# Hymba layer on eight cores: piece 1 loaded in quarters, finer waits, and a new order of the calls from the first load to y

## The chip, the cores and the metric

The kernel runs on eight NeuronCores of one Trainium2 chip. Each core has its own TensorE (PE), VectorE (DVE), ScalarE (ACT), GpSimd (POOL) and a sync engine (SP) that here only issues DMAs. The metric is the device time of the slowest core, in microseconds. Cores 0 to 3 are one die, cores 4 to 7 the other.

## What is computed

One decoder layer over 2048 positions of width 1024, in float32. Cut to what matters:

```python
xn = rms_norm(x, norm_mix)
proj = xn @ w_in            # q_a, k_a, v_a, c_h, c_b, c_c, q_m
attn = sliding_window_attention(rms(q_a), rms(k_a), v_a, sinks)   # window 128, 8 heads, 2 kv heads
conv = c_b * conv_w3(c_c * c_h)                                   # causal, width 3
mem_out = cross_attention(rms(q_m), rms_norm(mem, norm_mem) @ w_mem_kv)  # 256 memory rows
y = x + concat(rms(attn), rms(conv), rms(mem_out)) @ w_out
out = y + (silu(rms(y) @ w_gate) * (rms(y) @ w_up)) @ w_down      # hidden 2816
```

## The kernel before

Each core computes 256 positions, two tiles of 128 rows: x1 and x2. It also loads the tile before them, x0 (`halo_rows`), for the keys and the convolution, and all 256 rows of `mem` (m0, m1). All weights come from HBM in 46 **pieces** of 128 x 2048 floats (1 MB), into four slots of `weights_raw`. To multiply in float32 precision, ACT rounds a piece to `weights_high` (`high(i)`, line 784) and DVE takes the rest, `weights_low` = raw - high (`low(i)`, line 1098). Every product is three matmuls: high by high (line 154), one high by low and one low by high (155, 156).

Pieces 0 and 1 are those columns of w_in that give memory queries, keys and values (`project_a`). They are rounded in quarters (`high_chunk`, line 793, and `low_chunk`, line 1103); piece 0 is also loaded in quarters, piece 1 in one DMA. Pieces 2 and 3 are the queries (`project_q`), 4 and 5 the memory's keys and values (`project_mem`), 6 to 8 the convolution (`conv_channels`), 9 to 12 w_out, 13 onward the FFN.

A tile of x is turned by PE against an identity, in two halves of four transposes (`turn_x`, line 387: "x1a" is the first half of x1). Of each half, DVE multiplies the bank by the gains (`gain_turned`, line 1115, into the scratch `mem_kv`), ACT rounds that to `x_high` (`high_turned`, line 799), and DVE takes `x_low` (`low_turned`, line 1122). `warm_up(n)` issues n matmuls on a tile of ones whose result nobody reads; WARM_UP = 7, 1, 2 gives their numbers. The profile counts each of them as two instructions.

Later come: `scores(j, k)` (533), `maxima`, `exps`, `invert` and `scale_probs` for the softmax of twelve units j (ACT and DVE), `turn_probs(j)` (544), `take_pT(j)` (ACT), `window_values` (558), `memory_values` (571), `mean_squares` (585, sums for the norm of a group), `out_conv`, `out_attn` and `out_mem` (products with w_out), `add` (1269, the scaled product onto y) and `turn_y` (387 again). POOL refines every reciprocal root by one Newton step (`refine`, lines 161 to 164), scales the keys (`norm_heads`, 1448), and puts the sinks back (`reset_sinks`, 1464), without which `exps(4)` cannot start.

There is no scheduler. Each engine carries out its calls in the order in which the program writes them, and waits on semaphores: the order of the lines is the order of the work. PE's products for one tile go to one bank of PSUM (`bank_uses` says which uses follow each other on each of the eight banks); a use waits until the one before it in its bank has been read. Each `load(i)` waits until piece i - 4 is split.

The order at the start, on PE:

```python
pe.wait_ge(s.consts_set, 1)
warm_up(WARM_UP[0])
pe.wait_ge(s.ident_in, 16)
turn_x(1)                        # warm_up(1) between its halves
warm_up(WARM_UP[2])
project_a(0, 1, range(0, 2))     # piece 0, tile x1, quarters 0 and 1
turn_x(2)
project_a(0, 1, range(2, 4))
project_a(0, 2)
turn_x(0)
project_a(1, 1)
```

Of the kernel before, what the change touches and what calls it, by code (L numbers as in the profile page):

```python
# [19 lines left out]
T = TOK // P  # L20
# [4 lines left out]
MT = MEM // P  # L25
# [220 lines left out]
def build(nc, d, out):  # L246
    with ExitStack() as ctx:
# [13 lines left out]
        s.first_in = [sem(f"first_chunk{c}_in") for c in range(4)]  # L261
# [22 lines left out]
        TURNED = ["x1a", "x2a", "x1b", "x2b"] + [f"{tile}{half}" for tile in ("x0", "m0", "m1") for half in "ab"]  # L284
# [33 lines left out]
        def raw_count(i):  # L318

            return 16 * (i // RAW_SLOTS + (1 if i % RAW_SLOTS else 0))  # L320
# [10 lines left out]
        with nc.Block() as block:  # L331
            @block.sync
            def _(sp):
# [14 lines left out]
                def load_first(c):  # L348
                    part = slice(c * CHUNK, (c + 1) * CHUNK)
                    sp.dma_start(m.raw[:, 0, part], d["pieces"][0][:, part]).then_inc(s.first_in[c], 16)  # L350
# [12 lines left out]
                for i in range(MT):  # L363
                    sp.dma_start(m.mem[:, i, :], d["mem"][i]).then_inc(s.mem_in[i], 16)
                for i in range(3, 6):
                    load(i)
# [11 lines left out]
            def _(pe):  # L378
# [11 lines left out]
                def turn_x(slot):  # L390
                    rows = m.halo[:, :] if slot == 0 else m.y[:, slot - 1, :]
                    for b in range(2):
                        if slot == 1:
                            if b == 1:
                                warm_up(WARM_UP[1])
                            pe.wait_ge(s.first_x_in[b], 16)
                        elif b == 0:
                            pe.wait_ge(s.x_in[slot], 16)
                        use = U[f"x{slot}{'ab'[b]}"]
                        use.wait_free(pe)  # L400
                        turn(use, 4 * b, rows)
# [8 lines left out]
                def project_a(i, slot, parts=range(4)):  # L410
# [3 lines left out]
                    if i == 0 and parts[0] == 0:  # L414
                        use.wait_free(pe)
                    for c in parts:
                        if slot == 1:
# [4 lines left out]
                        at = slice(c * BANK + cols.start, c * BANK + cols.stop)  # L422
                        done = three_passes(pe, use[:, 0:cols.stop - cols.start], m.xh[:, 4 * i + c, own(slot)], m.xl[:, 4 * i + c, own(slot)],
                                            weights(m.wh, i)[:, at], weights(m.wl, i)[:, at],
                                            i == 0 and c == 0, i == 1 and c == 3)
                    if i == 1:
                        done.then_inc(use.filled, 1)
                    elif slot == 0:
                        done.then_inc(s.piece_used, 1)
# [243 lines left out]

                pe.wait_ge(s.consts_set, 1)
                warm_up(WARM_UP[0])
                pe.wait_ge(s.ident_in, 16)
                turn_x(1)
                warm_up(WARM_UP[2])
                project_a(0, 1, range(0, 2))
                turn_x(2)  # L680
                project_a(0, 1, range(2, 4))
                project_a(0, 2)
                turn_x(0)
                project_a(1, 1)
                project_a(1, 2)
                for i in A_PIECES:
                    project_a(i, 0)
# [885 lines left out]
```

## Time and profile before

| | us |
|---|---|
| median of 3 runs | 314.73 (313.89 to 315.25) |
| the profiled execution's own time | 314.56 |
| its span, on the slowest core (core 1) | 312.5 |
| spans of the eight cores | 310.2 to 312.5 |
| PE busy in the span of core 1 | 300.9 (96%) |
| DVE busy, ACT busy, POOL busy | 194.3, 169.5, 22.9 |

The span is the time from a core's first to its last instruction; 2.1 us of the execution's own time lie outside it. PE's busy time counts a matmul as long as it is in the array, so neighbours overlap: where a matmul follows the next without a gap, the distance between their starts is the true price.

### The profile page before, as it was taken

What the parts mean: (1) busy time and instruction counts of PE and PEld (TensorE: products, weight loads), DVE (VectorE), ACT (ScalarE), POOL (GpSimd) and SP (SyncE); (2) the same over time, 40 slices, a digit from 0 to 9 for tenths busy, and PEclk for the clock granted to TensorE, in tenths of its full rate; (3) what the DMA queues carried; (4) which work ended last, traced back from release to release, by engine and by line L of the source; (5) the groups of instructions that cost most, each with busy time, mean ns of one, the idle gap of its engine ahead of it and who ended that gap; (6) DMA issues with size and microseconds to landing.
All of it is one profiled execution on the core that took longest, in us unless ns stands there. A gap on an engine that the chain in (4) does not pass through costs nothing.

```text
span 312.5 us, 4882 instructions; the slowest of 8 cores (310.2 to 312.5 us)
## 1 busy us (share of the span) xinstructions
PE 300.9 (96%) x1993; PEld 268.0 (86%) x1993; DVE 194.3 (62%) x248; ACT 169.5 (54%) x260; POOL 22.9 (7%) x67
## 2 busy tenths in 40 slices
PE   5699999999999999999999999999999999999995
PEld 4588888799666878999999989898989999898984
DVE  0594795789876868849555454638284655545443
ACT  1387787997989948657253353433433524335300
POOL 0001133020152030000000000000000000000000
PEclk9789999999999999999999999999999999999999
DMA  5999995324043370383837355454445463640003
GB/s 145 241 316 356 336 332 180 126 101 159 10 149 124 136 263 8 134 271 110 291 138 265 139 185 220 151 214 172 167 173 201 153 253 136 251 154 0 0 2 134
DMA packets 8950, 53.89 MB, mean 172 GB/s; under 512 B 1120, under 2 KB 1248, under 8 KB 3040
## 3 DMA queue, kind: packets, MB, share of 16 engines
q1 hardware_dynamic: 8928, 53.58, 49.4%
q8 instruction: 16, 0.26, 0.3%
q14 instruction: 6, 0.05, 0.0%
HBM read 52.52 MB, written 1.05 MB: 171 GB/s over the span
## 4 chain that ended last, share of the span: by engine, by line
PE 89%; DMA 3%; DVE 3%; ACT 2%; SPq 1%; POOL 1%; issue 1%; DVEq 0%
PE bank L154 28%; PE bank L155 27%; PE bank L156 27%; DMA x_then_y<-in_x 3%; PE bank L387 2%; PE bank L533 1%; PE bank L544 1%; POOL log_conv L162 1%; ACT probs L900 1%; PE bank L571 1%; PE bank L558 1%; DVE conv_sum L1231 1%; DVE probs L1188 1%; SPq L350 1%; DVE x_then_y L1269 0%
## 5 line engine op out<-in xcount | busy, mean ns | idle before, releaser
L1098 DVE TENSOR_TENSOR weights_low<-weights_raw,weights_high 128x2048 fp32r<-128x2048 f32 x44 | 100.7, 2291 | 39.7 <-ACT weights_high L784 39.7
L784 ACT ACTIVATE weights_high<-weights_raw 128x2048 fp32r<-128x2048 f32 x44 | 83.8, 1911 | 76.0 <-PE bank L156 76.0
L154 PE MATMUL bank<-y_high,weights_high 128*128 128x256 f32 x352 | 99.2, 282 | 0.0
L156 PE MATMUL bank<-y_high,weights_low 128*128 128x256 f32 x352 | 98.9, 281 | 0.0
L155 PE MATMUL bank<-y_low,weights_high 128*128 128x256 f32 x352 | 98.9, 281 | 0.0
L154 PEld LDWEIGHTS bank<-y_high,weights_high 128*128 128x128 f32 x352 | 66.3, 188 | 0.7 <-issue 0.3
L155 PEld LDWEIGHTS bank<-y_low,weights_high 128*128 128x128 f32 x352 | 66.3, 188 | 0.4
L156 PEld LDWEIGHTS bank<-y_high,weights_low 128*128 128x128 f32 x352 | 66.3, 188 | 0.0
L155 PE MATMUL bank<-weights_low,hid_high 128*128 128x512 f32 x88 | 34.8, 395 | 0.0
L156 PE MATMUL bank<-weights_high,hid_low 128*128 128x512 f32 x88 | 34.8, 395 | 0.0
L154 PE MATMUL bank<-weights_high,hid_high 128*128 128x512 f32 x88 | 34.8, 395 | 0.0
L1299 DVE TENSOR_TENSOR silu_gate<-bank,rstd_row 128x512 f32<-128x512 f32 x11 | 7.6, 691 | 40.5 <-PE bank L156 38.0
L156 PEld LDWEIGHTS bank<-weights_high,hid_low 128*128 128x128 f32 x88 | 16.5, 187 | 4.1
L154 PEld LDWEIGHTS bank<-weights_high,hid_high 128*128 128x128 f32 x88 | 16.5, 188 | 3.6
L155 PEld LDWEIGHTS bank<-weights_low,hid_high 128*128 128x128 f32 x88 | 16.5, 187 | 3.5
L154 PE MATMUL bank<-weights_high,x_high 128*128 128x512 f32 (+1 forms) x40 | 16.2, 406 | 0.0
L155 PE MATMUL bank<-weights_low,x_high 128*128 128x512 f32 (+1 forms) x40 | 15.6, 389 | 0.0
L156 PE MATMUL bank<-weights_high,x_low 128*128 128x512 f32 (+1 forms) x40 | 15.5, 388 | 0.0
L954 ACT ACTIVATE silu_gate<-silu_gate 128x512 f32<-128x512 f32 x11 | 7.0, 633 | 15.5 <-DVE silu_gate L1299 15.5
L154 PE MATMUL bank<-x_high,weights_high 128*128 128x258 f32 (+1 forms) x48 | 13.8, 287 | 0.0
L154 PE MATMUL bank<-weights_high,mix_high 128*128 128x512 f32 x32 | 13.6, 424 | 0.1
L155 PE MATMUL bank<-x_low,weights_high 128*128 128x258 f32 (+1 forms) x48 | 13.5, 282 | 0.0
(203 smaller groups left out, 412.6 us busy)
## 6 DMA issues: line engine op xcount, KB each, us to landing
weights_raw<-in_pieces SPq DMA_DIRECT2D x45, 1024.0 KB, 6.0
mask<-in_masks SPq DMA_DIRECT2D x1, 1536.0 KB, 18.0
weights_raw<-in_pieces SPq DMA_DIRECT2D x4, 256.0 KB, 6.5
mem_rows<-in_mem SPq DMA_DIRECT2D x2, 512.0 KB, 17.6
out<-x_then_y SPq DMA_DIRECT2D x4, 256.0 KB, 2.3
x_then_y<-in_x SPq DMA_DIRECT2D x2, 256.0 KB, 6.0
x_then_y<-in_x SPq DMA_DIRECT2D x1, 512.0 KB, 10.2
halo_rows<-in_x SPq DMA_DIRECT2D x1, 512.0 KB, 13.6
```

Source lines behind the costliest of these rows:

```text
L154: pe.matmul(out, sh, mh, start=start, stop=False)
L155: pe.matmul(out, sh, ml, start=False, stop=False)
L156: return pe.matmul(out, sl, mh, start=False, stop=stop)
L162: steps.then_wait(pool.tensor_tensor(t, t, v4, ALU.mult))
L350: sp.dma_start(m.raw[:, 0, part], d["pieces"][0][:, part]).then_inc(s.first_in[c], 16)
L387: last = pe.transpose(use[:, c * P:(c + 1) * P], of[:, (at + c) * P:(at + c + 1) * P], m.ident[:, :])
L533: done = pe.matmul(use[:, n * KEYS:(n + 1) * KEYS], q, keys, start=True, stop=True)
L544: last = pe.transpose(use[:, (2 * b + n) * P:(2 * b + n + 1) * P], m.pr[:, unit_slots(u) + n, b * P:(b + 1) * P], m.ident[:, :])
L784: act.activation(weights(m.wh, i), m.raw[:, i % RAW_SLOTS, :], ACT.Copy).then_inc(s.high_ready, 1)
L954: act.activation(m.sg[:, :, :], m.sg[:, :, :], ACT.Silu).then_inc(s.silu_ready, 1)
L1098: dve.tensor_tensor(weights(m.wl, i), m.raw[:, i % RAW_SLOTS, :], weights(m.wh, i), ALU.subtract).then_inc(s.low_ready, 1)
L1299: dve.tensor_tensor(m.sg[:, :, :], by_token(use[:, :]), row(), ALU.mult).then_inc(use.emptied, 1)
```

## The change

Piece 1 is loaded in quarters as well, each with a semaphore of its own, and its quarters stand in a new place among the loads of x and mem. `project_a` becomes one call for each quarter; it issues high by high first, waits for the low half of x only ahead of the second matmul and for the low half of the weights only ahead of the third. The halves of a tile of x are turned by calls of their own. And all calls of all engines from the first load up to y stand in a new order. What is computed stays the same, and the loops of the FFN are untouched. The core of the diff:

```diff
-                load_first(0)
                 load_first_x(1)
-                for c in range(1, 4):
-                    load_first(c)
+                load_chunk(0, 0)
+                load_chunk(0, 1)
+                load_chunk(0, 2)
+                load_chunk(0, 3)
                 load_x(2)
-                load(1)
                 load_x(0)
+                load_chunk(1, 0)
+                load_mem(0)
+                load_chunk(1, 1)
+                load_chunk(1, 2)
+                load_chunk(1, 3)
                 load(2)
...
-                        if slot == 1:
-                            pe.wait_ge(s.low_ready, 4 * i + c + 1)
-                        if c == 0:
-                            pe.wait_ge(s.turned_low, turned(f"x{slot}{'ab'[i]}"))
...
+                    pe.wait_ge(s.high_ready, 4 * i + c + 1)
+                    pe.wait_ge(s.turned_high, turned(name))
+                    pe.matmul(out, sh, mh, start=(i == 0 and c == 0), stop=False)
+                    pe.wait_ge(s.turned_low, turned(name))
+                    pe.matmul(out, sl, mh, start=False, stop=False)
+                    pe.wait_ge(s.low_ready, 4 * i + c + 1)
+                    done = pe.matmul(out, sh, ml, start=False, stop=(i == 1 and c == 3))
...
+                turn_x(2, 1)
+                turn_x(0, 0)
+                turn_x(0, 1)
+                project_a(0, 2, 0)
...
                 conv_channels("b1", B_PIECE, 1, own_toks)
-                scores(8, 9)
                 window_values(0)
-                mean_squares("conv", (4,), MEAN_C, range(T))
                 turn_probs(4)
                 turn_probs(5)
-                scores(10, 11)
+                scores(8, 9)
+                mean_squares("conv", (4,), MEAN_C, range(T))
                 out_conv(0, 0)
+                mean_squares("attn0", (0,), MEAN_A, (0,))
+                out_conv(1, 0)
                 turn_probs(6)
-                out_conv(1, 0)
                 out_conv(0, 1)
                 turn_probs(7)
-                turn_probs(8)
                 out_conv(1, 1)
                 window_values(1)
-                mean_squares("attn0", (0,), MEAN_A, (0,))
-                turn_probs(9)
+                scores(10, 11)
+                turn_probs(8)
```

The first place that matters is PE's queue at its very start. `ones` is the tile of the warm-up, `x_then_y` holds x1 and x2. Before:

```order
L382 MATMUL bank<-ones 128x128 x7
L387 MATMUL bank<-ident,x_then_y 128x128 x4
L382 MATMUL bank<-ones 128x128
L387 MATMUL bank<-ident,x_then_y 128x128 x4
L382 MATMUL bank<-ones 128x128 x2
L154 MATMUL bank<-weights_high,x_high 128x512
L155 MATMUL bank<-weights_low,x_high 128x512
L156 MATMUL bank<-weights_high,x_low 128x512
```

Now:

```order
L395 MATMUL bank<-ident,x_then_y 128x128 x4
L390 MATMUL bank<-ones 128x128 x7
L395 MATMUL bank<-ident,x_then_y 128x128 x4
L390 MATMUL bank<-ones 128x128 x3
L428 MATMUL bank<-weights_high,x_high 128x512
L430 MATMUL bank<-weights_high,x_low 128x512
L432 MATMUL bank<-weights_low,x_high 128x512
```

The seven warm-up matmuls have moved from ahead of the first half of x1 to between its two halves, and the single one has joined the two behind it.

The second place is DVE's queue at the start, up to the first `x_low` of tile x2. The 128x512 `mem_kv` rows are the gains, the 128x512 `weights_low` rows the quarters. Before:

```order
L1115 TENSOR_TENSOR mem_kv<-bank,cols 128x512
L1103 TENSOR_TENSOR weights_low<-weights_raw,weights_high 128x512
L1122 TENSOR_TENSOR x_low<-mem_kv,x_high 128x4x128
L1103 TENSOR_TENSOR weights_low<-weights_raw,weights_high 128x512 x3
L1115 TENSOR_TENSOR mem_kv<-bank,cols 128x512 x2
L1122 TENSOR_TENSOR x_low<-mem_kv,x_high 128x4x128 x2
```

Now:

```order
L1143 TENSOR_TENSOR mem_kv<-bank,cols 128x512
L1150 TENSOR_TENSOR x_low<-mem_kv,x_high 128x4x128
L1143 TENSOR_TENSOR mem_kv<-bank,cols 128x512
L1131 TENSOR_TENSOR weights_low<-weights_raw,weights_high 128x512 x4
L1150 TENSOR_TENSOR x_low<-mem_kv,x_high 128x4x128
L1143 TENSOR_TENSOR mem_kv<-bank,cols 128x512
L1150 TENSOR_TENSOR x_low<-mem_kv,x_high 128x4x128
```

The gains of x1b have moved ahead of all four quarters of piece 0, so the quarters now stand behind the turning of x1b.

The third place is DVE's queue in the middle of the attention, from `low(8)` on. Before:

```order
L1098 TENSOR_TENSOR weights_low<-weights_raw,weights_high 128x2048
L1209 RECIPROCAL row_rcp<-row_sum 128x2 x2
L1217 TENSOR_TENSOR conv_c<-bank,rstd_sq_row 128x258
L1220 TENSOR_TENSOR conv_u<-bank,conv_c 128x258
L1217 TENSOR_TENSOR conv_c<-bank,rstd_sq_row 128x258
L1220 TENSOR_TENSOR conv_u<-bank,conv_c 128x258
```

Now, from `low(8)` to the next piece, `low(9)`:

```order
L1126 TENSOR_TENSOR weights_low<-weights_raw,weights_high 128x2048
L1158 TENSOR_REDUCE sum_sq_km<-mem_k_sq 128x8
L1155 TENSOR_SCALAR mean_sq_km<-sum_sq_km 128x8
L1231 RECIPROCAL row_rcp<-row_sum 128x2
L1210 SCALAR_TENSOR_TENSOR probs<-bank,rstd_q,mask 128x256 x2
L1215 TENSOR_REDUCE row_max<-probs 128x2
L1216 SCALAR_TENSOR_TENSOR neg_max<-row_max,neg_sink 128x2
L1239 TENSOR_TENSOR conv_c<-bank,rstd_sq_row 128x258
L1242 TENSOR_TENSOR conv_u<-bank,conv_c 128x258
L1126 TENSOR_TENSOR weights_low<-weights_raw,weights_high 128x2048
```

The sums of the memory keys' squares (`sum_sq_km`) stood ahead of `low(8)` and now follow it; `low(9)` stood 23 rows behind `low(8)` and now stands nine rows behind it, right after the first channel's `conv_c` and `conv_u`.

## Rows read from the trace of the kernel before

**Rows 1.** Spans and mean granted TensorE clock of three cores

```profile
core 1: 312.5 us, clock 0.989
core 3: 312.3 us, clock 1.000
core 6: 310.3 us, clock 0.995
```

**Rows 2.** Core 1, chain of waits, 14 to 24 us: start, us, what

```profile
4.44 10.20 DMA x_then_y<-in_x
...
16.56 0.43 PE bank L155
...
20.85 0.24 PE bank L154
...
21.55 0.87 PE bank L387 x8
```

**Rows 3.** Core 1, who PE waited for: us in total, times, longest

```profile
PE bank L387 <- DMA x_then_y<-in_x: 5.6, 3, 2.8
...
PE bank L585 <- POOL mix_sq L1456: 0.7, 1, 0.7
PE bank L533 <- ACT probs L900: 0.5, 1, 0.5
PE bank L387 <- DVE x_then_y L1269: 0.5, 1, 0.5
```

**Rows 4.** Core 1, busy: PE, PEld, DVE, ACT, POOL; clock, DMA share, GB/s

```profile
10.00:20.00 10.00, 8.06 (x31) 6.45 (x31) 6.37 (x11) 5.22 (x11) 0.00 (x0) 0.74 1.02 272
60.00:110.00 50.00, 48.70 (x334) 39.93 (x333) 42.19 (x87) 45.89 (x111) 9.53 (x23) 1.00 0.29 106
```

**Rows 5.** Core 1, PE in order of time: start, us, instruction, [idle before]

```profile
0.98 3.36 PE L382 MATMUL bank<-ones 128*128 128x128 f32 x14 [0.98 <-POOL ones L1466]
7.11 0.63 PE L387 MATMUL bank<-ident,x_then_y 128*128 128x128 f32 x4 [2.78 <-DMA x_then_y<-in_x]
...
8.85 1.12 PE L387 MATMUL bank<-ident,x_then_y 128*128 128x128 f32 x4 [0.89 <-DMA x_then_y<-in_x]
...
14.69 1.44 PE L387 MATMUL bank<-ident,x_then_y 128*128 128x128 f32 x8 [1.94 <-DMA x_then_y<-in_x]
...
22.18 0.48 PE L154 MATMUL bank<-weights_high,x_high 128*128 128x512 f32 x1
```

**Rows 6.** Core 3, PE in order of time

```profile
10.75 1.11 PE L387 MATMUL bank<-ident,x_then_y 128*128 128x128 f32 x4 [2.76 <-DMA x_then_y<-in_x]
...
21.99 0.48 PE L154 MATMUL bank<-weights_high,x_high 128*128 128x512 f32 x1
```

**Rows 7.** Core 6, PE in order of time

```profile
18.93 0.48 PE L154 MATMUL bank<-weights_high,x_high 128*128 128x512 f32 x1
```

**Rows 8.** Core 1, DVE and ACT in order of time, at the start

```profile
7.86 0.69 DVE L1115 TENSOR_TENSOR mem_kv<-bank,cols 128x512 f32<-128x512 f32 x1 [7.86 <-PE bank L387]
8.79 0.61 ACT L799 ACTIVATE x_high<-mem_kv 128x512 fp32r<-128x512 f32 x1
9.53 0.68 DVE L1122 TENSOR_TENSOR x_low<-mem_kv,x_high 128x512 fp32r<-128x512 f32 x1
...
19.07 2.50 DVE L1103 TENSOR_TENSOR weights_low<-weights_raw,weights_high 128x512 fp32r<-128x512 f32 x4 [0.21 <-ACT weights_high L793]
```

**Rows 9.** Core 1, issue of x0's load, and its time from issue to landing

```profile
5.95 0.76 SPq L346 DMA_DIRECT2D halo_rows<-in_x  x1
...
halo_rows<-in_x SPq DMA_DIRECT2D x1, 512.0 KB, 13.6
```

**Rows 10.** Core 1, DVE and POOL in order of time, in the attention

```profile
88.27 2.27 DVE L1098 TENSOR_TENSOR weights_low<-weights_raw,weights_high 128x2048 fp32r<-128x2048 f32 x1
...
88.35 2.25 POOL L162 TENSOR_TENSOR log_conv<-log_conv,mean_sq_conv 128x2 f32<-128x2 f32 x1
90.68 0.20 POOL L163 TENSOR_TENSOR log_conv<-cols,log_conv 128x2 f32<-128x2 f32 x1
```

More of the change, by code:

```diff
@@ L260, in build @@
         s = Parts()
-        s.first_in = [sem(f"first_chunk{c}_in") for c in range(4)]
+        s.chunk_in = [[sem(f"piece{i}_chunk{c}_in") for c in range(4)] for i in range(CHUNKED)]
         s.raw_in = [sem(f"raw{r}_in") for r in range(RAW_SLOTS)]
@@ L282, in build @@
         SQUARES = ["x", "k", "q", "xm", "km", "y"]
-        TURNED = ["x1a", "x2a", "x1b", "x2b"] + [f"{tile}{half}" for tile in ("x0", "m0", "m1") for half in "ab"]
+        TURNED = ["x1a", "x1b", "x2a", "x2b"] + [f"{tile}{half}" for tile in ("x0", "m0", "m1") for half in "ab"]
         SPLIT_Y = ["y0a", "y1a", "y0b", "y1b"]
@@ L388, in turn, with turn_x @@
                     last.then_inc(use.filled, 1)
-                def turn_x(slot):
+                def turn_x(slot, b):
                     rows = m.halo[:, :] if slot == 0 else m.y[:, slot - 1, :]
-                    for b in range(2):
-                        if slot == 1:
[L394 to L401, printed above, removed]
+                    if slot == 1:
+                        pe.wait_ge(s.first_x_in[b], 16)
+                    else:
+                        pe.wait_ge(s.x_in[slot], 16)
+                    use = U[f"x{slot}{'ab'[b]}"]
+                    use.wait_free(pe)
+                    turn(use, 4 * b, rows)
                 def turn_mem(i):
@@ L962, in _ @@
                 act.preload_act_table_set(ACT_SET)
+                high_turned(m.xh, "x1a", own(1))
                 act.wait_ge(s.cols_in, 16)
                 high_chunk(0, 0)
-                high_turned(m.xh, "x1a", own(1))
-                for c in range(1, 4):
-                    high_chunk(0, c)
-                high_turned(m.xh, "x2a", own(2))
+                high_chunk(0, 1)
+                high_chunk(0, 2)
+                high_chunk(0, 3)
                 high_turned(m.xh, "x1b", own(1))
                 steps.then_wait(square_x(1))
-                for c in range(4):
-                    high_chunk(1, c)
+                high_turned(m.xh, "x2a", own(2))
                 high_turned(m.xh, "x2b", own(2))
+                high_chunk(1, 0)
+                high_chunk(1, 1)
+                high_chunk(1, 2)
+                high_chunk(1, 3)
                 steps.then_wait(square_x(2))
@@ L1065, in _ @@
                 high_y("y1a")
+                high(15)
+                high_y("y0b")
                 def square_y(t):
@@ L1316, in _ @@
                 gain_turned("x1a", G_MIX)
+                low_turned(m.xl, m.xh, "x1a", own(1))
+                gain_turned("x1b", G_MIX)
                 low_chunk(0, 0)
-                low_turned(m.xl, m.xh, "x1a", own(1))
-                for c in range(1, 4):
-                    low_chunk(0, c)
+                low_chunk(0, 1)
+                low_chunk(0, 2)
+                low_chunk(0, 3)
+                low_turned(m.xl, m.xh, "x1b", own(1))
                 gain_turned("x2a", G_MIX)
-                gain_turned("x1b", G_MIX)
                 low_turned(m.xl, m.xh, "x2a", own(2))
-                low_turned(m.xl, m.xh, "x1b", own(1))
                 gain_turned("x2b", G_MIX)
-                for c in range(4):
-                    low_chunk(1, c)
                 low_turned(m.xl, m.xh, "x2b", own(2))
-                split_turned(m.xl, m.xh, "x0", own(0), G_MIX)
+                low_chunk(1, 0)
+                gain_turned("x0a", G_MIX)
+                low_chunk(1, 1)
+                low_chunk(1, 2)
+                low_chunk(1, 3)
+                gain_turned("x0b", G_MIX)
+                low_turned(m.xl, m.xh, "x0a", own(0))
+                low_turned(m.xl, m.xh, "x0b", own(0))
+                gain_turned("m0a", G_MEM)
+                gain_turned("m0b", G_MEM)
                 low(2)
@@ L1380, in _ @@
                 add("conv", 0, 1, None)
-                low_mix("pv0", range(0, 4), 0, "attn0")
                 group_means("attn0")
+                low(10)
+                invert(8)
+                add("conv", 1, 1, None)
+                invert(9)
+                low(11)
                 maxima(10)
```

263 lines of the change are left out of this document (134 added, 129 removed).

## The prediction, made before the changed kernel was run

> **What bounds the kernel now.** I read the cores first. Core 1 is last, core 3 only 0.2 us better, core 6 is 2.2 us ahead [rows 1]. The spans differ by what happens in the first 20 us, because from there on PE hardly waits. The chain of waits of core 1 shows it: the last transfer in it is the load of x2, issued at 4.44 and there 10.20 us later, and from 14.69 on the chain is PE and nothing else for as far as the view reaches [rows 2, 5]. The list of whom PE waited for says the same: 5.6 us for x in three waits at the start, and then only three waits of note in the whole kernel, 0.7, 0.5 and 0.5 us [rows 3]. So a microsecond won before PE's unbroken run is a microsecond of the time, if the engines that feed PE can follow; and besides it there are 1.7 us of waits to win in the middle.
>
> The start has two costs on core 1. PE waits 1.94 us for x2 at 14.69, having done only two of the eight quarter products that piece 0 allows for x1 and x2 [rows 5]. And it runs at the lower of its clocks for part of it: the granted clock between 10 and 20 us is 0.74 [rows 4], a mean over stretches at 1.2 and at 2.4 GHz. In the chain a 512-wide matmul takes 0.43 us at first and 0.24 (0.23 on the average of its neighbours) later [rows 2]: a quarter product of three is 1.3 us at the low clock, 0.70 at the high one. After the wait for x2, PE was at the low clock for 4 us.
>
> Take as a mark the first product of piece 1 with x1 (call it M). By then piece 0 is multiplied with x1 and x2, and x1, x2 and x0 are turned, before as after. M is at 22.18 on core 1, 21.99 on core 3, 18.93 on core 6 [rows 5 to 7].
>
> **The change at the start, step by step (core 1).** PE now turns x1a as soon as it lands, 7.11, and is done by 8.0. Then come the seven warm-up matmuls, which took 3.36 us in all from 0.98 [rows 5]. They end at about 11.1, so x1b, there at 8.85 before, is turned only now: 11.1 to 11.5 at the high clock, to 12.0 at the low one. That is a loss of two to three microseconds for x1b. What it buys is that PE is busy without a gap from 7.11 on, and that three quarter products instead of two fit ahead of x2.
>
> What follows x1b hangs on DVE, whose queue now has x1b's gains ahead of piece 0's quarters. Four quarters took 2.50 us, so 0.62 each when nothing is between; gains and x_low count 0.62 to 0.69, ACT's x_high 0.61 [rows 8]. So x1b's gains end at 12.1 to 12.6, the quarters at 12.7, 13.3, 14.0 and 14.6 (or 0.5 later each). The third quarter product needs the third low quarter and ends at 14.2 to 14.8. That is when x2 lands: nothing ahead of it on the queue has grown (x1b and quarter 0 only change places), so I keep 14.69. PE then does x2a (0.44, half of the 0.87 for eight transposes [rows 2]), the fourth quarter product (0.70), x2b (0.44), x0 (0.87): 17.1 to 17.2.
>
> x0 must be there by 16.3. Before, it landed at 5.95 + 13.6 = 19.55 [rows 9], with the whole of piece 1 ahead of it: 1.5 MB in 4.9 us after x2, 0.82 us for 256 KB. Now it is next after x2, and lands at 14.65 + 1.6 = 16.3. It just fits.
>
> DVE again: x1b's x_low 15.2 to 15.7, x2a's gains 15.9 to 16.4, ACT's high half 16.5 to 17.0, x_low 17.2 to 17.7. The first matmul of x2's products needs only the high half, the second the low half: here the finer wait saves what the old order would pay, and up to 0.3 us of wait is left. Four quarter products are 2.8 us, so **M comes at 20.0 to 20.3 instead of 22.18, 2.0 us earlier.** On core 3, x1b landed at 10.75 [rows 6], just when the warm-up ends there; the same sum gives 19.8 to 20.1 for 21.99. On core 6 it gives about 20 for 18.93: that core loses a microsecond, which costs nothing, as it was 2.2 us ahead. All cores come to lie together, and the last of them gains **2.0 us**.
>
> Piece 1 comes later now, behind x0 and with m0 among its quarters: at 0.82 us per 256 KB its quarters land at 17.1, 19.6, 20.4 and 21.2. After M, PE has one quarter product, the turning of m0 (0.87) and three more; the last quarter's low half is asked for at 23.5 and ready at 21.2 + 0.65 + 0.65 = 22.5. Hidden, by 1.0 us. If the small transfers ran at the 272 GB/s that 10 to 20 us show as a mean [rows 4] (0.96 us for 256 KB), the last quarter would be 0.9 us later: still hidden. The three extra issues cost SP up to 0.76 us each, as x0's did [rows 9], while several transfers are queued ahead of them; they delay nothing.
>
> **The change in the middle.** (a) The wait for POOL's folded squares (0.7) ends: the sums for conv now stand behind two turned units and two scores, some 2 us of PE work. (b) The wait of scores 10 and 11 for the exponentials of the memory units (0.5) ends: they now stand behind all of `out_conv` and `window_values(1)`, over 8 us later in PE's work. (c) The wait of the turning of y for the last adds (0.5) stays: its surroundings are the same. So 1.2 us to gain [rows 3]. (d) New: `out_conv(0, 1)` needs the bank of `out_conv(0, 0)`, which waits for conv's root and POOL's Newton step; by my count of PE against ACT it comes 0.3 us short. (e) New: on DVE `low(9)` now falls at the time when POOL refines and scales the memory keys. The rows show what that can do: a POOL instruction on two numbers a row, issued at 88.35 while DVE was in a `low` from 88.27, took 2.25 us and ended with it; its neighbour took 0.20 [rows 10]. So a `low` can hold POOL for up to 2.2 us. The Trainium skill has the rule for it (GPSIMD Engine Reference, Key points: GpSimd shares its SBUF interfaces with VectorE and contends with DVE instructions that have two SBUF inputs); the trace agrees, with 2.25 against 0.20 us. The keys then are ready about 71 us, and PE comes for them (`turn_km`) at about 71: between nothing and 0.4 us. I count (d) and (e) together at 0.4. ACT and DVE work that moved elsewhere I count at nothing: it is the same work, hidden behind PE, which is busy 48.7 of the 50 us from 60 to 110; but ACT is busy 45.9 of them [rows 4], and if PE comes earlier that cover is thin. The middle gives 1.2 - 0.4 = **0.8 us**.
>
> Sum, against the profiled execution's own 314.56 (0.17 below the median of the runs): 314.56 - 2.0 - 0.8 = 311.76, **311.8**.
>
> **The rivals.** *The middle gives nothing:* new waits of about a microsecond take what (a) and (b) give, so that only the start counts, and that a little short (1.5 of 2.0): 313.1. For it speaks ACT's load; against it, that ACT had 4.1 us idle between 60 and 110 [rows 4]. *The quarters of piece 1 are late.* The Trainium skill (DMA: Bandwidth & Descriptors, Rules for kernel authors) wants at least 1 MiB in a transfer for the best bandwidth, which this change gives up for piece 1. The mechanism here: if small transfers cost half as much again (1.23 us for 256 KB instead of 0.82), the last quarter lands at 21.2 + 4 x 0.41 = 22.8 or, with m0 slowed too, 23.2, is ready at 24.5, and PE waits 1.0 us: 312.8. Against it stands the order of landing, which leaves the quarters 1 us of room. *The start does not change:* if x0 or x2 land 2 us later than I count, on whichever core is unlucky, M stays near 22 and only the middle is left: 313.8. *POOL held, ACT behind it, slower than before:* PE comes 3.2 us earlier through the middle, ACT has 4.1 us to give, and each `low` that holds POOL ahead of `exps(4)` or of conv's root takes up to 2.2 of ACT's time. Two such holds (4.4) leave ACT 3.5 short: 314.56 + 0.3 = 314.9, and a third, at the attention's roots, makes it 317.1. It decides from 4.1 us of held ACT on. Against it: before, the same hold at 88.35 did not show as a wait of PE.
>
> **How the numbers follow.** My forecast (311.0 to 312.6) has 0.53; the middle that gives nothing 0.22; late quarters 0.08; the unchanged start 0.08; the held POOL 0.09. 0.5% is 1.57 us, about what a measurement of this kernel can tell from none: faster means under 313.1, slower over 316.3. Faster: 0.53 + 0.08 + half of 0.22 = 0.72. Slower: half of the held POOL, with what I may have overlooked in so many moves, 0.06. Same: 0.22. The range of 310.3 to 314.2 holds the first four cases and, below, the case that (c) and (d) vanish too and M comes at 19.8.
>
> **What would show it.** The first product of piece 1 with x1 on the slowest core at 20.0 to 20.3; the wait for x2 under 0.5 us, no low clock behind it; the cores' spans within 1 us of each other and core 6 later than before; no wait of PE for piece 1; no wait for POOL's squares or for the memory units' exponentials; a POOL instruction of about 2 us near 67 to 70. It would be wrong if M is not before 21.5, or if PE's waits between 60 and 120 sum to more than the 1.7 us of before.

## The result, and the profile after

The changed kernel takes 312.0 us (median of 4 runs, 311.69 to 312.55) where the kernel before takes 314.46 on the same chip (4 runs, 313.89 to 315.25): a ratio of 0.991, with a 95% interval from 0.9888 to 0.9933. The profiled execution took 312.23 us; the sum of the prediction had given 311.76. Executions in which one die ran slow are left out of every median and ratio here, and only one of experiment 2 is left.

The cores first, as [rows 1]. All eight lie within 1.6 us of each other, 308.5 to 310.1 (before 2.2 between cores 1 and 6 alone):

```profile
core 1: 310.1 us, clock 1.000
...
core 3: 309.5 us, clock 0.999
...
core 5: 309.0 us, clock 1.000
core 6: 309.1 us, clock 1.000
core 7: 309.8 us, clock 0.998
```

Whom PE waited for on core 1 answers to [rows 3]:

```profile
PE bank L395 <- DMA x_then_y<-in_x: 6.0, 1, 6.0
PE bank L428 <- ACT weights_high L818: 0.7, 1, 0.7
PE bank L395 <- DVE x_then_y L1291: 0.5, 1, 0.5
PE bank L505 <- POOL mem_kv L1479: 0.3, 1, 0.3
```

The three waits for x have become one, at the very start. The waits for POOL's squares (0.7) and for the exponentials (0.5) are gone, the one for y's last adds is the same 0.5, and there are two new ones: 0.7 for the high half of a quarter of piece 1, 0.3 for the memory keys. (On cores 0 and 3 the wait for a high half, 0.82 and 1.20 us, is another one: for the first quarter of piece 0, at about 11 us.) The windows of core 1 answer to [rows 4]:

```profile
10.00:20.00 10.00, 10.00 (x54) 8.28 (x52) 7.57 (x12) 4.94 (x9) 0.00 (x0) 1.00 0.99 268
60.00:110.00 50.00, 49.64 (x331) 40.28 (x329) 39.84 (x84) 42.74 (x106) 11.65 (x27) 1.00 0.36 125
```

From 10 to 20 us PE is busy throughout and the granted clock is 1.00, not 0.74; from 60 to 110 it is busy 49.64 us, not 48.70. In order of time the same core reads (to be laid beside [rows 5]):

```profile
6.00 1.08 PE L395 MATMUL bank<-ident,x_then_y 128*128 128x128 f32 x4 [6.00 <-DMA x_then_y<-in_x]
6.88 3.19 PE L390 MATMUL bank<-ones 128*128 128x128 f32 x14
9.86 1.06 PE L395 MATMUL bank<-ident,x_then_y 128*128 128x128 f32 x4
...
14.04 0.60 PE L395 MATMUL bank<-ident,x_then_y 128*128 128x128 f32 x4
...
15.18 0.60 PE L395 MATMUL bank<-ident,x_then_y 128*128 128x128 f32 x4
15.75 1.09 PE L395 MATMUL bank<-ident,halo_rows 128*128 128x128 f32 x8
...
19.53 0.40 PE L428 MATMUL bank<-weights_high,x_high 128*128 128x512 f32 x1
...
20.24 1.04 PE L395 MATMUL bank<-ident,mem_rows 128*128 128x128 f32 x8
22.01 0.50 PE L428 MATMUL bank<-weights_high,x_high 128*128 128x512 f32 x1 [0.74 <-ACT weights_high L818]
```

M, the first product of piece 1 with x1, is the row at 19.53 (22.18 before). The last row is the new wait, at quarter 1 of piece 1. On ACT the same place shows what was late:

```profile
17.99 0.61 ACT L818 ACTIVATE weights_high<-weights_raw 128x512 fp32r<-128x512 f32 x1
21.33 1.90 ACT L818 ACTIVATE weights_high<-weights_raw 128x512 fp32r<-128x512 f32 x3 [2.72 <-DMA weights_raw<-in_pieces]
```

ACT has quarter 0 at 17.99 and then stands idle for 2.72 us until quarter 1 has landed, at 21.3. The chain of waits names the same transfer, quarter 1, issued at 8.29 and landed 13.01 us later; line 349 is the issue of m0 ahead of it:

```profile
7.26 1.00 SPq L349
...
8.29 13.01 DMA weights_raw<-in_pieces
```

How each of these loads fared can be read by itself. On core 1, x0, quarter 0, m0 and quarter 1 (issued at 4.92, 5.68, 7.26 and 8.29), with the us from issue to landing:

```profile
halo_rows<-in_x SPq DMA_DIRECT2D x1, 512.0 KB, 10.8
...
weights_raw<-in_pieces SPq DMA_DIRECT2D x1, 256.0 KB, 11.9
...
mem_rows<-in_mem SPq DMA_DIRECT2D x1, 512.0 KB, 12.0
...
weights_raw<-in_pieces SPq DMA_DIRECT2D x1, 256.0 KB, 13.0
```

The same on all cores of the changed kernel, as the time from the landing before:

```
core                   0      1      2      3      4      5      6      7
x0 landed at       14.72  15.70  14.32  15.49  14.28  14.55  14.86  14.92
+ quarter 0         2.76   1.88   0.62   3.22   0.68   3.60   2.96   0.64
+ m0                1.51   1.72   1.69   1.31   1.31   1.31   1.55   1.33
+ quarter 1         0.69   2.01   0.64   0.68   0.60   0.68   0.64   0.66
+ quarters 2, 3     1.25   1.26   2.95   1.34   2.49   1.33   1.34   2.81
quarter 1 at       19.68  21.31  17.27  20.70  16.87  20.14  20.01  17.55
```

m0 took 1.3 to 1.7 us everywhere. Most quarters took 0.6 to 0.8, but on every core one or two of them took much longer. The four together took 4.7 us on the mean of the cores (3.8 to 5.6), or 1.18 us each.

**The account by a mark.** Two marks split the kernel: M, and the first turning of y, which comes between 114 and 118 us; from there to the end no call differs, and the cores need 194.3 to 194.7 us in both kernels. Read off each core's timeline, M and the stretch from M to y are:

```
core                 0      1      2      3      4      5      6      7
before   M       21.41  22.18  21.18  21.99  19.80  21.60  18.93  21.01
         M to y  96.01  95.98  95.98  95.97  95.98  95.96  97.02  95.99
changed  M       19.10  19.53  19.36  19.42  19.10  18.86  19.14  20.41
         M to y  95.09  96.25  95.01  95.77  94.99  95.79  95.35  95.03
```

The stretch has a floor: 95.97 before, 95.0 now. That 0.97 us is what the middle gives. What lies above the floor is what was lost behind M: 1.24 us on core 1, nearly all of it at quarter 1 of piece 1, and 0.77 on core 3, in small steps at piece 1's quarters. So for core 1: 2.65 (M) + 0.97 (middle) - 1.24 (piece 1 late) = 2.38 us, and its turning of y indeed goes from 118.16 to 115.78; the span goes from 312.5 to 310.1.

### The profile page after: what moved, and what is told of

It reads as the page before. It is cut to its first block, busy times and chain, and to the rows that moved or that the text cites. A ratio compares the mean times of both kernels' runs of the same rounds, so it can differ in the third digit from the quotient of the medians.

```text
span 310.1 us, 4906 instructions; the slowest of 8 cores (308.5 to 310.1 us)
## 1 busy us (share of the span) xinstructions
PE 299.3 (97%) x1993; PEld 266.7 (86%) x1993; DVE 194.2 (63%) x248; ACT 169.0 (55%) x260; POOL 22.5 (7%) x67
## 4 chain that ended last, share of the span: by engine, by line
PE 88%; DMA 4%; SPq 2%; ACT 2%; POOL 1%; issue 1%; DVE 0%; ACTq 0%; DVEq 0%
PE bank L154 26%; PE bank L155 26%; PE bank L156 26%; DMA weights_raw<-in_pieces 4%; PE bank L540 2%; PE bank L551 2%; PE bank L565 1%; PE bank L395 1%; SPq L353 1%; PE bank L428 1%; PE bank L432 1%; PE bank L430 1%; POOL rstd_km L164 1%; PE bank L578 1%; ACT probs L922 1%
## 5 line engine op out<-in xcount | busy, mean ns | idle before, releaser
L156 PE MATMUL bank<-x_high,weights_low 128*128 128x258 f32 (+1 forms) x48 | 13.5, 282 | 0.0
L156 PE MATMUL bank<-weights_high,mix_low 128*128 128x512 f32 x32 | 12.6, 395 | 0.0
L155 PE MATMUL bank<-weights_low,mix_high 128*128 128x512 f32 x32 | 12.6, 394 | 0.0
## 6 DMA issues: line engine op xcount, KB each, us to landing
halo_rows<-in_x SPq DMA_DIRECT2D x1, 512.0 KB, 10.8
```

Source lines behind the costliest of these rows:

```text
L155: pe.matmul(out, sh, ml, start=False, stop=False)
L156: return pe.matmul(out, sl, mh, start=False, stop=stop)
```

## The experiments

All times are medians; every kernel was timed beside the kernel before, on the chip it ran on: 315.08 us for experiments 1 to 4, 315.04 on another chip for 5 to 8. My theory was the prediction's, amended by the profile: about 2.6 us come from the start, 1.0 from the middle, and 1.2 is lost to quarter 1 of piece 1.

**1. The start alone.** All of the new start, with the old order from the turning of q to the gates (not shown whole: the calls of PE, ACT, DVE and POOL in that stretch stand as before).

```diff
-                turn_q(0)
+                rstd_row()
+                turn_k()
                 project_mem(4, 0)
                 turn_mq()
-                turn_k()
-                rstd_row()
+                turn_q(0)
...
-                scores(8, 9)
-                mean_squares("conv", (4,), MEAN_C, range(T))
+                scores(10, 11)
                 out_conv(0, 0)
```

> The changed kernel's loads, finer waits and order up to the end of the keys' projection, and from the queries' projection on the order of before. My theory, two gains that add: the start is worth 1.9 us and the middle 0.5 us of the 2.4 us by which the turning of y came earlier. So the turning of y begins at about 116.2 us on the slowest core (118.2 before, 115.8 after), PE again waits for POOL's squares and for the memory units' exponentials, and the time is 0.994 of before. Rival: the start's gain is real only because the new middle lets ACT and DVE follow; with the old middle they are the bound, PE's waits between 60 and 120 us grow past 2.5 us and the ratio is 0.997 or more.

Measured: 313.99 us, ratio 0.996 (0.9929 to 0.9991). The interval holds my 0.994 as well as the rival's 0.997; what the rival needed, waits of more than 2.5 us between 60 and 120 us, did not come: they sum to 1.7. On the same chip experiments 3 and 4, with the new start and the new middle, took 312.27 to 313.28 us in eight executions, this kernel 313.24 to 316.40 in ten. The old waits are back, here on core 0:

```profile
PE bank L428 <- ACT weights_high L818: 2.8, 1, 2.8
PE bank L592 <- POOL mix_sq L1487: 0.6, 1, 0.6
PE bank L540 <- ACT probs L925: 0.5, 1, 0.5
PE bank L395 <- DVE x_then_y L1291: 0.5, 1, 0.5
```

and the floor of the stretch from M to y is the old one (95.87 to 96.02 on four cores). Two things took more than I expected. On core 1 the stretch is 97.66, and 0.36 us of that was lost at piece 1's quarter 1. The rest comes right behind the two old waits: PE falls to the low clock, as its window shows.

```profile
82.00:90.00 8.00, 6.89 (x34) 5.27 (x35) 6.35 (x11) 6.75 (x22) 3.40 (x5) 0.79 0.36 132
```

(PE busy, PEld, DVE, ACT, POOL; granted clock 0.79; core 2 of this kernel has 1.00 there and a stretch of 95.87.) Core 0 has 0.81 there and 97.14. Set against core 2 instruction by instruction, both cores lose 1.44 us while their matmuls take 0.63 us. So the waits that the new middle removes cost their 1.2 us on every core, and on two of the eight 1.4 us were lost behind them. That the waits brought the clock down is likely from the order of events and not shown: the other six cores have the same waits and no fall. And on cores 0 and 4 the first quarter of piece 0 came late (waits of 2.75 and 1.86 us), the products after it ran at the low clock, and M came at 21.2 and 21.4, though the start is that of the changed kernel, whose M was 19.1 on both: landing times vary by a microsecond or two from run to run.

**2. The middle alone.** The old start with the new middle: the same calls exchanged the other way round.

```diff
-                rstd_row()
-                turn_k()
+                turn_q(0)
                 project_mem(4, 0)
                 turn_mq()
-                turn_q(0)
+                turn_k()
+                rstd_row()
```

> The start of before, and from the end of the queries' projection on the order of the changed kernel. My theory: the waits for POOL's squares (0.7) and for the exponentials (0.5) are gone, a wait of 0.3 for the memory keys is new, and the ratio is 0.998 (0.5 to 0.9 us less). Rival: the middle's order only pays when PE comes early, so here nothing is won: the same time, and the turning of y at 118.2 on core 1 as before.

Measured: 316.63 us in a single execution, so there is no ratio; only the profile can be read. The mark gives 95.64 to 95.66 on cores 0, 1 and 7, 0.3 less than the old floor, and part of the difference to 95.0 is a wait that neither whole kernel has:

```profile
PE bank L387 <- DMA x_then_y<-in_x: 3.3, 1, 3.3
...
PE bank L387 <- ACT proj L846: 0.3, 1, 0.3
PE bank L498 <- POOL mem_kv L1448: 0.3, 1, 0.3
```

This is core 1. The turning of q now comes before ACT has taken q out of its bank; on core 2 the same wait is 3.1 us, on cores 4 and 5 it is 1.5 and 2.4. On core 2 ACT had stood idle for piece 3, which landed at 30.8 us (27.3 to 30.8 by core), and was still behind when q was due at 42:

```profile
30.77 1.92 ACT L784 ACTIVATE weights_high<-weights_raw 128x2048 fp32r<-128x2048 f32 x1 [2.57 <-DMA weights_raw<-in_pieces]
```

The mended waits are gone on all cores, the 0.3 for the keys is there on all. So in this profile the new middle did not stand on the old start: ACT is behind when q is due on every core, and on three cores (2, 4 and 5) y is turned later than on any core of the kernel before (118.8 to 120.5 against 118.2). How large its effect on the time is by itself stays unmeasured.

**3. Piece 1 in one transfer.**

```diff
-                load_chunk(1, 0)
+                sp.dma_start(m.raw[:, 1, :], d["pieces"][1]).then_inc(s.chunk_in[1][0], 16)
                 load_mem(0)
-                load_chunk(1, 1)
-                load_chunk(1, 2)
-                load_chunk(1, 3)
```

> The changed kernel, with piece 1 loaded in one transfer of 1 MB where its first quarter stood (behind x0, ahead of mem's first half); its quarters are still rounded one by one. Theory A (small transfers are slow): PE's wait of 0.7 us on core 1 for piece 1's second quarter comes from quarters that need 1.8 to 2.0 us each; one whole transfer lands at about 19 to 20 us and the wait is gone or under 0.2, the time equal or 0.5 us less than the changed kernel's 312.0. Theory B (the order is what counts, m0 stands between the quarters): PE waits for the whole of piece 1 at its first product, from 19.5 to about 20 to 21 us, and loses 0.5 to 1.5 us there: 312.5 to 313.

Measured: 312.61 us, ratio 0.9906 (0.9871 to 0.9942), not to be told from the changed kernel. The wait for weights is gone, and the piece as a whole is taken by ACT from 17.65 to 19.98 on, by core, all four quarters in a row. Core 1:

```profile
19.48 2.18 ACT L815 ACTIVATE weights_high<-weights_raw 128x512 fp32r<-128x512 f32 x4
```

A megabyte is complete here before the changed kernel's core 1 had its second quarter (21.31). From x0's landing to that of the whole piece it took 3.6 us on the mean of the cores (2.9 to 3.9). Theory A is borne out in the trace, where the wait is gone and the piece is quicker; theory B's wait at the first product did not come. M came later instead, 20.4 to 21.0 on four cores, with waits of up to 0.6 us for x0 and 0.3 for m0. M to y is at the floor, 95.0, on four of the eight.

**4. m0 behind the quarters.** m0 is loaded, and turned, behind piece 1's quarters.

```diff
                 load_chunk(1, 0)
-                load_mem(0)
                 load_chunk(1, 1)
                 load_chunk(1, 2)
                 load_chunk(1, 3)
+                load_mem(0)
...
                 project_a(1, 1, 0)
-                turn_mem(0)
                 project_a(1, 1, 1)
                 project_a(1, 1, 2)
                 project_a(1, 1, 3)
+                turn_mem(0)
```

> The changed kernel, with mem's first half loaded and turned behind all quarters of piece 1 instead of between them. Theory: m0's 512 KB ahead of the second quarter cost it 1.7 us of landing, so the quarter now lands at about 19.6 and PE's wait of 0.7 (core 1) to 1.2 us (core 3) is gone; the time is 0.5 to 0.8 us less than the changed kernel's, about 311.4. Rival: PE has no 0.9 us of transposes to fill the time and waits all the same for quarters at the pace at which they come, so nothing is won.

Measured: 312.38 us, ratio 0.9905 (0.9869 to 0.9941). ACT on core 1:

```profile
18.08 2.18 ACT L818 ACTIVATE weights_high<-weights_raw 128x512 fp32r<-128x512 f32 x4
```

The same four quarters, still 256 KB each, are all there in time: no idle time in ACT's row where there were 2.72 us. PE's wait for the high half of a quarter of piece 1 is gone on all cores, two cores keep 0.24 us for a low half. (The 1.2 us that I had expected to go on core 3 was its wait for the first quarter of piece 0, which m0 does not touch.)

But the quarters were not quick. From x0's landing to the last quarter's it took 4.81, 4.46, 4.94, 4.89, 5.62, 5.02, 4.53 and 5.19 us on the eight cores, 4.9 on the mean or 1.23 each, with nothing between them; the slowest core with one transfer (3.86) was quicker than the quickest here. So both things made quarter 1 late: in quarters the piece needs 1.4 us more than whole, and m0 in front of quarter 1 adds its own 1.5. Taking away either was enough to end PE's wait. The time did not follow, within the noise: the slowest core of this profile is one whose M was late (20.86, core 5) and which had no wait to lose.

**5. The warm-ups first.** The seven warm-up matmuls ahead of x1a, the single one between the halves, as before; loads and all else as changed.

```diff
-                pe.wait_ge(s.ident_in, 16)
-                turn_x(1, 0)
                 pe.wait_ge(s.consts_set, 1)
                 warm_up(WARM_UP[0])
-                turn_x(1, 1)
+                pe.wait_ge(s.ident_in, 16)
+                turn_x(1, 0)
                 warm_up(WARM_UP[1])
+                turn_x(1, 1)
```

> The changed kernel with the first transposes as before: the seven warm-up products ahead of x1a, the single one ahead of x1b; loads and all else as in the changed kernel. Theory (the start's gain comes with TensorE busy without a gap from x1a on, which keeps the high clock): TensorE pauses again between x1a and x1b, part of 10 to 20 us falls to the low clock (granted mean under 0.9 on some cores), the first product of piece 1 with x1 comes at 20.3 to 21.5 on the slowest core, time 312.8 to 314. Rival (the gain is all in the loads' order, x2 and x0 early): that product at 19.5 to 20 as in the changed kernel, time 311.7 to 312.5. Cores on which x1b lands early may not differ.

Measured: 312.25 us, ratio 0.9898 (0.9854 to 0.9942): the rival's figure. M was 18.2 to 19.1 on six cores, even earlier than in the changed kernel, since x1b is turned 2.6 us sooner (7.23 on core 1). On cores 5 and 6, which waited 2.6 and 2.9 us for the first quarter, the products ran at the low clock. Core 5:

```profile
11.05 0.80 PE L428 MATMUL bank<-weights_high,x_high 128*128 128x512 f32 x1 [2.64 <-ACT weights_high L818]
11.64 0.63 PE L430 MATMUL bank<-weights_high,x_low 128*128 128x512 f32 x1
12.07 0.63 PE L432 MATMUL bank<-weights_low,x_high 128*128 128x512 f32 x1
```

with a granted clock of 0.50 from 11 to 14 us; the same matmul took 0.39 at the high clock. Their M still came at 20.1 and 19.8, no later than on the changed kernel's slowest core (20.41). Filling PE behind x1a goes with a high clock when a load is late, but it was not what made the kernel faster. Nor does a still earlier M buy much: core 1, first of all with M at 18.18, then waited 0.93 us for m0 and 0.24 for quarter 1, its stretch is 97.02, and it turned y at 115.20, no earlier than core 5 (115.12) with M at 20.13.

**6. x0 behind piece 1.**

```diff
-                load_x(0)
                 load_chunk(1, 0)
                 load_mem(0)
                 load_chunk(1, 1)
                 load_chunk(1, 2)
                 load_chunk(1, 3)
+                load_x(0)
```

> The changed kernel with x0 loaded behind all four quarters of piece 1 (and m0) instead of ahead of them; TensorE still turns it at the same place. Theory (x0 has to be there when the halves of x2 are turned, so its early load is a needed part of the gain): TensorE waits for x0, which lands at 20.5 to 21.5, 4 to 5 us late, in the low clock behind it; the first product of piece 1 with x1 at about 25 to 26; piece 1 is then there early, no wait for it; time 316 to 318. Rival (x0's turning is covered, since the products of piece 0 with x2 run on DVE's pace anyway): 312.5 or less.

Measured: 319.59 us, ratio 1.0139 (1.0094 to 1.0183). Core 5, the last:

```profile
22.25 1.97 PE L395 MATMUL bank<-ident,halo_rows 128*128 128x128 f32 x8 [6.81 <-DMA halo_rows<-in_x]
23.87 0.78 PE L428 MATMUL bank<-weights_high,x_high 128*128 128x512 f32 x1
24.45 0.63 PE L430 MATMUL bank<-weights_high,x_low 128*128 128x512 f32 x1
```

PE waits 4.1 to 6.8 us for x0, does 2 to 11 matmuls at the low clock behind it, and M comes at 25.7 to 28.8. The wait is the expected one, up to 1.8 us longer than I had said; M and the time exceeded my figures by up to 2.8 and 1.6 us. M to y is 95.0 on all eight cores: with M this late nothing is late for PE any more. The early load of x0 is a needed part, since x0's turning now stands ahead of x2's products.

**7. The low half of piece 9 earlier.**

```diff
+                low(9)
                 maxima(4)
                 gate(0)
-                low(9)
```

> The changed kernel with the low half of piece 9 ahead of the fourth maxima and the first gate on VectorE, so that it ends before GpSimd comes to the roots of the memory keys. Theory (the 2.2 us GpSimd instruction beside VectorE's low half of piece 9 is what makes TensorE wait 0.3 us for the keys): no GpSimd instruction of over 1 us near 69, the wait of TensorE for GpSimd's memory keys gone, turning of y 0.3 us earlier in relation to its start, time 311.7 to 312. Rival (the wait has another cause, such as ScalarE's root or the low half of another piece): the wait stays at 0.3 or more.

Measured: 312.17 us, ratio 0.9891 (0.9852 to 0.993), so no difference in the time that can be told. In the trace it decides the mechanism. First DVE (its row is `low(9)`) and POOL of the changed kernel, core 1:

```profile
68.65 2.28 DVE L1126 TENSOR_TENSOR weights_low<-weights_raw,weights_high 128x2048 fp32r<-128x2048 f32 x1
```

```profile
68.55 0.20 POOL L163 TENSOR_TENSOR log_km<-cols,log_km 128x8 f32<-128x8 f32 x1
68.83 2.16 POOL L164 TENSOR_TENSOR rstd_km<-rstd_km,log_km 128x8 f32<-128x8 f32 x1
71.07 1.18 POOL L1479 TENSOR_TENSOR mem_kv<-mem_kv,rstd_km 128x256 f32<-128x256 f32 x2
```

and now POOL with `low(9)` moved, core 2, whose `low(9)` runs from 65.45 to 67.7:

```profile
67.12 0.69 POOL L161 TENSOR_TENSOR log_km<-rstd_km 128x8 f32<-128x8 f32 x1 [17.02 <-ACT rstd_km L852]
...
68.45 0.20 POOL L164 TENSOR_TENSOR rstd_km<-rstd_km,log_km 128x8 f32<-128x8 f32 x1
68.73 1.20 POOL L1479 TENSOR_TENSOR mem_kv<-mem_kv,rstd_km 128x256 f32<-128x256 f32 x2
```

The same instruction on 8 numbers a row takes 2.16 us beside `low(9)` and 0.20 without it, and in the moved kernel it is the one at 67.12 that is stretched, to 0.69, by `low(9)`'s last half microsecond. PE's wait for the keys is gone on all cores, and M to y falls from 95.0 to 94.44 to 94.80 on seven of them: 0.2 to 0.6 us, a little more than the wait. The slowest core (4) had M at 20.45 and two other losses, 0.38 us for a low half at 37.53 among them.

**8. The old coarse waits.**

```diff
-                    pe.wait_ge(s.turned_high, turned(name))
-                    pe.matmul(out, sh, mh, start=(i == 0 and c == 0), stop=False)
                     pe.wait_ge(s.turned_low, turned(name))
-                    pe.matmul(out, sl, mh, start=False, stop=False)
                     pe.wait_ge(s.low_ready, 4 * i + c + 1)
+                    pe.matmul(out, sh, mh, start=(i == 0 and c == 0), stop=False)
+                    pe.matmul(out, sl, mh, start=False, stop=False)
```

> The changed kernel with the old coarse waits: each quarter product waits for both low halves ahead of its first matmul, instead of each ahead of the matmul that reads it. Theory (the finer waits save up to what VectorE's x_low and low quarters lag: 0.2 to 0.5 us at the products of x2 and of piece 1, since there TensorE is close behind VectorE): the first product of piece 1 with x1 0.2 to 0.5 later, the wait in front of quarter 1 of piece 1 longer by the low quarter (0.6 to 0.7), in all 0.5 to 1.2 us slower, 312.5 to 313.2. Rival (the finer waits are worth nothing, the order of loads and calls does it all): within 0.2 us of the changed kernel at the same places.

Measured: 313.08 us, ratio 0.9938 (0.9913 to 0.9963), 312.21 to 314.13 in ten executions. The changed kernel was 312.0 with a ratio of 0.991 (0.9888 to 0.9933), and experiments 5 and 7, which keep the finer waits and ran on this chip, took 311.50 to 312.83 in nine (median 312.24). M came at 19.6 to 21.5 (mean 20.41, against 19.37 in the changed kernel). Part of it is at x2's first product, on core 0:

```profile
15.94 1.04 PE L395 MATMUL bank<-ident,halo_rows 128*128 128x128 f32 x8
17.25 0.47 PE L429 MATMUL bank<-weights_high,x_high 128*128 128x512 f32 x1 [0.28 <-issue]
```

From x0's turning to that product it is 1.31 us, in the changed kernel 0.79 (15.18 to 15.97), and about half of these 0.52 is won back up to M (x0 to M 4.17 against 3.92). The rest is at the first product of x1: six cores waited 0.8 us for a low or high quarter there with x1b long turned, core 6 0.72, core 1 2.45 us, its first matmuls slower behind it. The place at x2 was the expected one, the larger cost at x1 I had not foreseen, and the wait at quarter 1 of piece 1 was less common than expected (0.55 and 0.18 us on two cores). The intervals of the two ratios overlap, but against experiments 5 and 7 the old waits are 0.8 us slower in the time and M is 1.0 us later on the mean of the cores, near the 0.8 and 0.25 us found at the two places. So the finer waits are worth most of a microsecond, of the 1.6 us by which M came earlier on the mean of the cores (21.01 to 19.37).

Not tried: DVE's new order at the start (x1b's gains ahead of the quarters) by itself, x1b's load behind quarter 0 of piece 0 in the new order, and experiments 3 or 4 together with 7, which are the versions I would expect to be best. No version measured beats the changed kernel by more than the noise.

## Why the prediction came out right, and where it did not

**M.** Forecast 20.0 to 20.3 on core 1 instead of 22.18; it was 19.53. The mechanism is there: one wait for x at the start, no pause up to M, granted clock 1.00. From the turning of x2 to M it took 5.49 us, where the sum had 5.3 to 5.6. That M came still earlier is luck of the landings: x1a was turned at 6.00, not 7.11, and x2 landed at 13.93 and was turned at 14.04, not 14.69; in other profiles of the same load order x1a landed anywhere from 3.7 to 7.4 us. x0 landed at 4.92 + 10.8 = 15.7, in time by 0.05 us where I had allowed nothing, and experiment 6 shows what lies behind that: 4 to 7 us if it comes last. Two cores waited 0.82 and 1.20 us for the first quarter of piece 0, a wait that the sum does not have. Core 6 lost 0.2 us, where I had said a full microsecond, and the cores' spans differ by 1.6 us, not by less than 1. The slowest M is core 7's, at 20.41, a tenth above the forecast and not on the core I worked it out for. I had named the busy PE behind x1a as what the late x1b buys. Experiment 5 takes this away and the time stays: the clock it keeps is worth something on two of eight cores, and none of it showed in the time. The finer waits, to which the sum gives no price of their own, are worth most of a microsecond (experiment 8).

**Piece 1's quarters: the step that failed.** I had them landing at 17.1, 19.6, 20.4 and 21.2 and wrote "hidden, by 1.0 us". On core 1 they landed at 17.58, 21.31, 21.96 and 22.57, and it cost core 1 0.74 us of waiting and 1.24 in all. The term mis-sized is the 0.82 us for a quarter of 256 KB, which I had taken from transfers of 512 KB and 1 MB. On core 1 the four took 5.15 us, 1.29 each; on the mean of the cores they took 1.18 each here and 1.23 in experiment 4. m0's 1.6 us between quarters 0 and 1 was sized rightly: it was 1.72 on core 1 and 1.3 to 1.7 on all. So the rival "the quarters are late" had it: 1.23 us for each, 6.5 to 6.9 us from x0 to the last quarter where core 1 has 6.87, and 1.0 us of loss. What it had not is that the time is not lost evenly: most quarters take 0.6 to 0.8 us and one or two take 1.2 to 3.6. Why, no run here shows. The Trainium skill (DMA: Bandwidth & Descriptors, Rules for kernel authors) asks for transfers of 1 MiB or more for the best bandwidth. The traces agree, with 3.6 us for the piece in one transfer (experiment 3) against 4.9 in four (experiment 4). On the mean of the cores quarter 1 came at 19.2, before the forecast's 19.6, because x0 had landed early; core 1 was 1.7 us later than forecast, and it was the one that ended last.

**The middle.** Forecast 0.8; the floor of the stretch fell by 0.97, of which the waits below explain 0.87. (a) and (b) came as said, 1.2 together (0.66 and 0.53); (c) stayed at 0.51. (d), 0.3 us for the bank of `out_conv(0, 0)`, did not appear on any core: my count of PE against ACT was off by at least that. (e) came as said, 0.32 us at `turn_km`, with the 2.16 us instruction on POOL; experiment 7 shows the cause. The Trainium skill's remark that GpSimd contends with VectorE instructions that read two SBUF inputs (GPSIMD Engine Reference, Key points) agrees, with 2.16 against 0.20 us.

**The sum.** 314.56 - 2.0 - 0.8 = 311.76 was forecast, 312.23 measured in the profiled execution. In the forecast's own terms: the start gave 2.65 - 1.24 = 1.4 rather than 2.0, the middle 0.97 rather than 0.8. That the total lies within 0.5 us of the forecast is in part luck: the 1.24 us that the sum did not have met 0.65 us of M and 0.17 of the middle that it did not have either. The early M and the late quarter are not independent: PE comes 0.5 us earlier to a quarter that lands when it lands, so that part of the better M was given back at once.

**The rivals.** "The middle gives nothing" is out: the floor of the stretch fell, and experiment 1, which has no new middle, is slower than experiments 3 and 4 on its chip. "The start does not change" is out by M. "The quarters are late" came true as said above, inside a forecast that otherwise held. "POOL held, ACT behind it": one hold appeared and cost 0.3, not the 3.5 it needed; but experiment 2 shows ACT's cover to be thin elsewhere: on the old start it is late for q by 0.3 to 3.1 us.

## What to carry to other kernels

Split a kernel at two marks and compare each core's stretches: a shortest stretch that several cores share is a floor, and what a core has above it is a wait to look for. Take the price of a transfer from transfers of its own size: 256 KB cost 0.82 us by the bytes and 1.2 as measured. Look at the landings themselves before blaming what stands between them, and reckon on the unluckiest core, not on the mean. A wait worth half a microsecond may be removed in vain when it is not on the core that ends last, and two such waits close together were followed, on two cores of eight, by 1.4 us lost at the low clock.

## What the runs showed of the hardware

- The low clock also comes in the middle of the kernel: in experiment 1, waits of 0.65 and 0.52 us within 2.1 us, and a granted clock of 0.79 from 82 to 90 us on core 1 and 0.81 on core 0, but 1.00 on core 2 after the same waits. Cost: 1.44 us on each of the two cores. Whether the waits caused it is not shown.
- On core 0 of the kernel before, the granted clock of 12 to 14 us is given as 1.00 while the 128x512 matmuls there take 0.63 us each, as they do under a granted clock of 0.50 in experiment 5, and not 0.39. The durations are the safer sign. By them every core of the kernel before ran 2 to 9 of its first products' matmuls at the low clock; in the changed kernel no core did.

```profile
12.00:14.00 2.00, 2.00 (x6) 1.57 (x6) 1.50 (x3) 0.73 (x2) 0.00 (x0) 1.00 0.96 266
```

```profile
12.77 0.63 PE L156 MATMUL bank<-weights_high,x_low 128*128 128x512 f32 x1
13.20 0.63 PE L154 MATMUL bank<-weights_high,x_high 128*128 128x512 f32 x1
```

- Loaded in four transfers of 256 KB in a row, piece 1 took 4.5 to 5.6 us by core from x0's landing; in one transfer of 1 MB, 2.9 to 3.9 us (experiments 4 and 3, one profile each). Three of the four quarters took 0.6 to 0.9 us each, and one, the first or the third, 2.4 to 3.6.
- What a load's transfers deliver varies over a few microseconds: 144 GB/s from 14 to 16 us and 416 from 20 to 22 on core 1 of the changed kernel, at a DMA share of about 1 in both. Windows of 2 us (columns as in [rows 4]):

```profile
14.00:16.00 2.00, 2.00 (x14) 1.62 (x14) 1.35 (x3) 0.91 (x3) 0.00 (x0) 1.00 0.98 144
...
20.00:22.00 2.00, 1.27 (x10) 0.94 (x8) 0.02 (x2) 0.65 (x2) 0.00 (x0) 1.00 1.06 416
```
